# New tables of order for the five engines of a hybrid decoder layer

**Profiler page.** One profiled execution on the slowest core, in us unless ns is written; L12 is line 12 of the kernel. 1 busy time (PEld: TensorE's weight loads), 2 busy tenths in 40 slices (PEclk: granted clock), 3 DMA queues, 4 the chain that ended last, 5 costly groups with the idle time before them and its releaser, 6 DMA issues.

```text
span 1571.0 us, 28032 instructions; the slowest of 8 cores (1568.9 to 1571.0 us)
## 1 busy us (share of the span) xinstructions
PE 1533.0 (98%) x8935; PEld 758.5 (48%) x8935; DVE 1066.2 (68%) x1727; ACT 781.7 (50%) x1381; POOL 226.4 (14%) x321
## 2 busy tenths in 40 slices
PE   5999999999999999999999999999999999999996
PEld 2444444444444655555565654444444444444444
DVE  5985755756686667856656579785687665575568
ACT  4416415315556776775666756644531531531553
POOL 3100100101362222200000000003410100100124
PEclk9999999999999999999999999999999999999998
DMA  9411601604284010132122211475051430430405
GB/s 251 72 28 28 99 1 28 95 1 72 38 205 118 2 21 15 29 55 35 34 42 44 53 28 21 96 146 134 2 81 27 68 54 1 68 54 1 68 1 215
DMA packets 29613, 95.31 MB, mean 61 GB/s; under 512 B 3232, under 2 KB 5408, under 8 KB 26912
## 3 DMA queue, kind: packets, MB, share of 16 engines
q0 software_dynamic: 23472, 65.19, 24.8%
q1 hardware_dynamic: 6000, 28.34, 5.2%
HBM read 133.52 MB, written 16.78 MB: 96 GB/s over the span
## 4 chain that ended last, share of the span: by engine, by line
PE 91%; DVE 3%; POOL 2%; ACT 2%; issue 1%; DMA 1%; DVEq 0%; ACTq 0%; POOLq 0%
PE bank L544 30%; PE bank L569 17%; PE bank L692 10%; PE bank L706 5%; PE bank L826 5%; PE bank L592 5%; PE bank L868 4%; PE bank L852 3%; PE bank L760 2%; PE bank L776 2%; PE bank L622 2%; PE bank L437 2%; PE bank L741 2%; PE bank L490 1%; DMA s_hT<-xT 1%
## 5 line engine op out<-in xcount | busy, mean ns | idle before, releaser
L569 PE MATMUL bank<-s_actT,s_wd 128*128 128x512 bf16 (+1 forms) x1456 | 307.8, 372 | 0.5 <-DVE s_actT L1386 0.5
L1442 DVE SCALAR_TENSOR_TENSOR s_hT<-bank,s_hT 128x512 f32<-128x512 f32 (+1 forms) x264 | 173.3, 672 | 76.7 <-PE bank L569 75.7
L569 PEld LDWEIGHTS bank<-s_actT,s_wd 128*128 128x128 bf16 x1456 | 142.1, 98 | 162.6 <-issue 1.7
L692 PE MATMUL bank<-s_xnT,s_watt 128*128 128x512 bf16 x704 | 165.5, 379 | 0.0
L544 PE MATMUL bank<-s_xnT,s_wsm 128*128 128x512 bf16 x640 | 153.0, 379 | 0.0
L544 PE MATMUL bank<-s_xnT,s_wgu 128*128 128x512 bf16 x640 | 152.7, 379 | 0.0
L544 PE MATMUL bank<-s_xsm,s_wgu 128*128 128x512 bf16 x640 | 152.0, 379 | 0.0
L1576 DVE TENSOR_TENSOR s_tmp<-bank,s_bias 128x512 f32<-128x512 f32 (+1 forms) x200 | 100.8, 550 | 52.0 <-PE bank L741 32.8
L982 ACT ACTIVATE s_ff<-bank 128x512 f32<-128x512 f32 x40 | 23.8, 596 | 224.8 <-PE bank L544 224.8
L1136 ACT ACTIVATE s_pT<-s_tmp 128x512 bf16<-128x512 f32 (+1 forms) x160 | 91.5, 598 | 28.5 <-DVE s_tmp L1576 26.9
L1748 POOL DMA_DIRECT2D s_wgu<-wgu x40 | 21.2, 536 | 550.9 <-PE bank L544 544.3
(11 more groups left out here) (213 smaller groups left out, 2434.4 us busy)
## 6 DMA issues: line engine op xcount, KB each, us to landing
s_wgu<-wgu POOLq DMA_DIRECT2D x44, 512.0 KB, 9.0
s_wd<-wd POOLq DMA_DIRECT2D x44, 256.0 KB, 13.3
s_watt<-watt POOLq DMA_DIRECT2D x33, 256.0 KB, 3.9
hsp<-s_hT SPq DMA_DIRECT2D x4, 2048.0 KB, 14.0
s_hT<-hsp SPq DMA_DIRECT2D x4, 2048.0 KB, 9.5
s_hT<-xT POOLq DMA_DIRECT2D x6, 1024.0 KB, 17.2
outT<-s_hT SPq DMA_DIRECT2D x6, 1024.0 KB, 4.0
s_whg<-whg POOLq DMA_DIRECT2D x8, 512.0 KB, 12.4
```

The source lines that it names most:

```text
L569: i = h.matmul(banks[db][:, 0:hi - lo], lhsT=wd[f][:, jj, m * 128:(m + 1) * 128], rhs=actT[f][:, jj, tt * 512 + lo:tt * 512 + hi], start=j ...
L692: i = h.matmul(banks[proj_bank(n)][:], lhsT=watt_of(k, s_)[:, kc * 128:(kc + 1) * 128], rhs=xnT[:, kc, tsl(tt)], start=kc == 0, stop=kc == 7)
L1442: h.scalar_tensor_tensor(out=x_, in0=banks[db][:, 0:hi - lo], scalar=0.5, in1=x_, op0=ALU.mult, op1=ALU.add).then_inc(s["res"], 1)
```

**Old kernel.**

| | before |
|---|---|
| time, median of 3 runs | 1571.5 us |
| profiled execution, span of the slowest core | 1571.0 us |
| TensorE busy | 1533.0 us (98%) |
| VectorE busy | 1066.2 us (68%) |
| ScalarE busy | 781.7 us (50%) |
| GpSimd busy | 226.4 us (14%) |
| chain that ended last, share of TensorE | 91% |
| bias add of attention (L1576), mean of one | 550 ns |
| exponential of attention (L1136), mean of one | 598 ns |

**Task.**

```python
h = h + 0.5 * _swiglu(_rmsnorm(h, ffn1_norm[l]), ffn1_w_gate_up[l], ffn1_w_down[l])
h = h + _mixer(_rmsnorm(h, mix_norm[l]), w_in[l], lower_bounds[l], hg_out_norm[l],
               w_branch_hg[l], w_branch_att[l], w_out[l])
h = h + 0.5 * _swiglu(_rmsnorm(h, ffn2_norm[l]), ffn2_w_gate_up[l], ffn2_w_down[l])
...
return _rmsnorm(h, final_norm)
```

```python
y_hg = _hgrn2(hg_q, hg_f, hg_i, hg_og, lower_bound, hg_out_norm)
...
merged = (jax.nn.sigmoid(gate_hg) * (y_hg @ w_branch_hg)
          + jax.nn.sigmoid(gate_att) * (y_att @ w_branch_att))
return merged @ w_out
```

**Patch.** The five strings that the program prints the engines' instructions by are replaced. Streams, instructions, waits and buffers are those of before. The number of runs (a letter with its count) goes on TensorE from 673 to 929, on ScalarE from 485 to 673, on VectorE from 565 to 788, on GpSimd from 76 to 102, on SyncE from 5 to 7. The diff, cut to the ends, the end of attention and the two short tables:

```diff
 ORDER_PE = """
-a9 f4 a f a2 f4 a2 f2 a2 h3 f4 a f a3 h a4 f5 h2 a4 h a f3 a3 f3 h f3 h2 f2 h2 f9 h3 f h3 f5 h3 f h4 f5 h5 e f e30 h2 e f
...
-u3 q4 u2 q u2 q6 u2 q4 A2 u A2 u A2 u3 A2 u A2 u2 A u A3 u A4 u4 B2 u2 B5 N4 B2 N2 B5 N B2 N2 B6 N B N2 B7 N5 B7 N3 B7
...
-i5 g7 i7 g5 i5 j11 d2 j10 d2 j14 d2 j5 d12
+a10 f3 a f a f a4 f4 h2 f3 a f a2 h a f3 a4 f h2 f a2 h a h a f2 a4 f h f6 h3 f5 h f5 h2 f h2 f2 h2 f4 h4 f h2 f3 h f2
...
+q3 u q u q2 A3 u2 q4 A u q2 u q2 A q u2 A q A q2 A u2 q u q3 A2 q A q6 u A q2 A q2 A u3 q A u A3 q u q2 u2 q u2 A2 q2
+u2 A u A3 q u A2 q2 u q2 u q A u2 q2 A u q u2 q u q A q2 A2 u q A u2 q2 u A q2 A2 u2 A q2 A2 q A2 u A2 u A2 u A u11 B2
+u2 B6 N3 B N2 B5 N B2 N2 B5 N2 B2 N2 B4 N B N B2 N2 B4 N B N2 B2 N2 B6 N2 B N2 B2 N B5 N3 B5 N B2 N2 B2 N B3 N B2 N2
...
+i2 j7 d j3 d j8 d j d j8 d j5 d j d j d3 j3 d2 j d j d5
 """
 ORDER_DVE = """
-0 a2 x6 a x2 a x3 a x3 a x2 h2 X a x3 a x5 h2 x8 h2 X W X2 f X h X W4 h2 f2 X4 f h 0 h6 f2 W h6 e W2 e22 W e8 h f W e
...
-i2 g i5 g i j g j3 i j4 i j i3 j3 k j4 k3 j3 k4 j2 k3 j4 k j5 k2 j k2 j5 k8 j4 k16
+a 0 a 0 a x5 a x6 a x4 a x h X a h x3 a x5 h2 x8 X W h W h X2 W f X h2 W2 h X f2 X3 W h f h4 X h2 f W f h6 e3 W e5 W2
...
+i3 g3 i7 g2 i2 j i j i j2 i j8 k2 i2 j k j k2 j k j k j2 k3 j k j k2 j2 k j k j3 k j3 k j2 k5 j k3 j3 k j2 k j k14
 """
 ORDER_POOL = """
-l7 a2 l7 a6 f F8 f l F6 f F4 f h b2 h b4 h4 b12 o2 h2 b6 p2 s6 o2 p s3 p s3 p s4 p s5 p s3 p s o3 s4 p2 s4 p s4 p s3 o
-s p s3 p s5 p s4 o3 s3 p s4 A2 o18 A o4 A o3 B12 w2 c3 G2 c21 G2 g G4 g G8 g G6 g d22
+l6 a2 l2 a l4 a4 l a l f F8 f F2 f F6 l f F2 h2 b2 h b h b2 h b13 o2 h p b3 h2 b3 p s3 p s2 o s p s3 p s3 p s5 p s4 p
+s o s3 o p s3 p s5 p o s3 o s p s3 o s3 p s5 p s5 p o s o s3 p o s3 o6 A2 o18 A B A o B w B9 w B c8 G2 c15 G2 c G2 g
+G4 g G4 g G8 g d22
 """
 ORDER_SP = """
-0 y4 o12 w4 k10
+0 y2 o y2 o11 w4 k10
 """
```

More of the change, by code:

```diff
@@ L36 @@
 ORDER_PE = """
[L37 to L46, removed]
@@ L47 @@
-q3 u2 A q2 u A2 u2 q u2 q3 u3 q u q6 u q u3 q11 u3 q4 u3 q3 A q3 u q2 A q u3 q5 u2 q2 u q3 u2 q3 u q A u3 q2 u A q u q
-u3 q4 u2 q u2 q6 u2 q4 A2 u A2 u A2 u3 A2 u A2 u2 A u A3 u A4 u4 B2 u2 B5 N4 B2 N2 B5 N B2 N2 B6 N B N2 B7 N5 B7 N3 B7
-N5 B7 N4 B7 N3 B5 N B2 N4 B7 N3 B6 N B N3 B4 w2 N2 w4 N2 B w16 c2 w16 c g i c i w14 g2 w c2 w11 i6 c2 g2 i4 g3 i2 g2
-i4 g4 i g3 i5 g2 i g3 i5 j2 g j29 i2 j g i3 g7 i4 g4 i4 g3 i3 g7 i3 g i4 g3 i g i2 g2 i2 g i g2 i g4 i7 g5 i5 g j32 g
-i2 g2 i2 g5 i5 g5 i2 g2 i3 g7 i2 g2 i2 g i5 g4 i7 g7 i4 g2 i3 g3 i5 g j32 g i2 g7 i5 g7 i2 g3 i4 g i3 g3 i7 g2 i2 g5
@@ L52 @@
-i5 g7 i7 g5 i5 j11 d2 j10 d2 j14 d2 j5 d12
+a10 f3 a f a f a4 f4 h2 f3 a f a2 h a f3 a4 f h2 f a2 h a h a f2 a4 f h f6 h3 f5 h f5 h2 f h2 f2 h2 f4 h4 f h2 f3 h f2
+h4 f h e31 h2 f e h2 f3 h f3 h2 f h2 f6 h f h2 f h2 f2 h2 f3 h4 f h3 f7 h7 f4 h f2 h2 f h4 f4 h f h4 f e31 h2 e f h2
+f4 h f2 h2 f h2 f4 h f3 h4 f h f2 h f3 h4 f h3 f6 h f h4 f h f3 h f3 h5 f h2 f3 h f h4 e f e30 h2 e f h2 f h f4 h f2
+h2 f4 h f3 h6 f4 h f2 h3 f h2 f3 h f h f3 h7 f5 h3 f2 h4 f4 h f h3 e3 h e8 b e b e9 b e b e p2 e4 p2 e b2 p2 e4 p b q2
@@ new lines @@
+p q2 b p v2 p v2 q v2 q s2 v2 q2 s v2 p s4 p q s q p2 s2 v2 s q p q s4 p v s v q p2 s2 q p s v2 p s4 q2 s v2 p2 s2 v2
+s p v2 q s4 p v s v p2 s2 v2 s q s p s3 p s q v2 q s2 p2 s2 v2 s2 q s q p s p v2 s2 p2 s2 q p2 v s3 v q s v2 p2 s2 q v
+s u s v p s q s2 v p s q v p2 s2 q v s v s q s2 u q p s p q s q p2 s2 v u v s p2 s q s q s2 v2 s q2 p u p s2 q2 v2 s p
+s q2 p s3 v u s v q2 s2 v2 u s q2 v2 s q u s3 p q s v p v s q s u v q s v q s2 u p2 s2 u q s p v q u q p u q u s2 q v
+s2 q u q s2 p s q p u s q u p2 s2 v q2 s v u s q u q p s2 q s u2 q p s q2 u v u q2 s2 v q s q s u2 s2 q s q s u2 q3 u
@@ new lines @@
+q2 u q u q4 u q2 u q u2 q u q3 u q u2 q u q4 u q u q2 u2 q4 u q2 u2 q3 u q3 u q4 u2 q2 u q u q u2 q2 u q2 u2 A u q4 u
+q2 u3 q3 u A q u2 q u q u q4 u q u2 q2 u q2 u q u q u q3 u q3 u q2 u3 q3 u q A q5 u3 q4 u q2 u q2 u2 q4 u q u q u q3 u
+q2 u2 q u q2 u2 q4 u q u2 q3 u2 q2 u q2 u q2 u q u q u q u q3 u q3 u2 q2 u q3 u2 q u q2 u q3 u2 q u q3 u q2 u q u q u2
+q3 u q u q2 A3 u2 q4 A u q2 u q2 A q u2 A q A q2 A u2 q u q3 A2 q A q6 u A q2 A q2 A u3 q A u A3 u q u2 q2 u q2 A2 q2
+u2 A u A3 q u A2 q2 u q2 u q A u2 q2 A u q u2 q u q A q2 A2 u q A u2 q2 u A q2 A2 u2 A q2 A2 q A2 u A2 u A2 u A u11 B2
@@ new lines @@
+u2 B6 N3 B N2 B5 N B2 N2 B5 N2 B2 N2 B4 N B N B2 N2 B4 N B N2 B2 N2 B6 N2 B N2 B2 N B5 N3 B5 N B2 N2 B2 N B3 N B2 N2
+B5 N B N B N2 B5 N B N2 B N2 B2 w B2 N w B w5 N w N w11 c w6 c w12 c w4 c w i w8 i g w3 i w c2 w2 i w8 g3 c i2 c i2 g
+i3 g i g4 i6 g4 i2 g i g i g i2 g3 i g2 i4 j i g j30 i2 g j i g i g3 i g i g2 i2 g4 i g3 i4 g2 i g i g2 i g2 i6 g5 i
+g2 i6 g4 i g2 i3 g i4 g5 i4 g i j32 g i2 g2 i3 g4 i g i2 g4 i g3 i7 g6 i3 g i3 g i g4 i2 g2 i4 g i g2 i g i g i g2 i3
+g2 i g3 i4 j i j g j30 g i2 g4 i g i2 g2 i3 g2 i g4 i g i4 g2 i g i g2 i4 g2 i2 g i g6 i5 g i2 g4 i2 g2 i5 g4 i3 g j
@@ L64 @@
-B65 c7 B2 c12 g c9 g2 c12 g6 i g2 i g6 i3 g6 i3 g2 i4 g9 i3 g i g8 i g6 i4 g5 i3 g3 i g8 i4 g6 i3 g2 i2 g i g7 i2 g8
-i3 g8 i2 g i3 g7 i4 g8 i4 g6 i3 g5 i g5 i3 g8 i3 g i2 g7 i4 g i2 g4 i g5 i g3 i3 g4 i2 g i2 g4 d2 g d48
+a8 02 a4 f a4 f a3 f a3 f a2 f5 h f6 h f h f h f2 h f3 h f h2 f2 h f h f h2 f8 h f6 h3 f3 h f3 h f h2 f4 h f3 h f h f
+h2 f4 h3 f4 h f5 h f h2 f2 h f2 h f h f2 h f4 h f6 h f h3 f7 h f h3 f7 h f h3 f5 h f3 h3 f5 h f h2 f h f h2 f8 h2 f7
+h3 f2 h f5 h f2 h2 f h f7 h4 f3 h f h f3 h f2 h2 f h2 f4 b3 f b21 p b p3 b3 p3 b4 p b2 p b p2 b3 q p2 b2 q v p v p3 v
@@ new lines @@
+p q2 v p2 v s p v s2 p2 q p v p v2 s q p3 s v s v2 p q p3 v3 s p3 s2 q v p2 v p2 v s p3 s2 p3 v p v q v s2 p2 s p v3 q
+p3 v p v s v s2 p3 v q v2 p4 s v p2 s q p s v p4 v q s p u p s2 p2 q p3 v2 u v q p s p2 s2 q p3 v p v2 q s p2 v s2 p q
+v2 p4 q v2 u v s q s2 v q p2 v u p q s v s2 q p4 u q u v2 u v p2 s p q u s2 q p4 q v2 u q v u s p3 u s2 u q p2 u p2 q
+v u v q u v u p s q s2 p q p u2 q v u2 q v u s q s u s u2 q3 u v u q2 u3 q u q u q t u t q u2 t2 q t2 q u t2 q u3 q u
+t q t q u q t3 q u2 q t2 q u t q2 u q u q u3 q2 u2 q2 u3 q2 u4 q u q u q u2 q u q u q u q u q u q u q u2 q u q t u t q
@@ new lines @@
+t2 u q2 u2 t q t q2 u2 t q t u t q u q u t2 u t q t2 q t2 q u2 q2 u3 q2 u q u2 q3 u2 q u q u2 q u q2 u4 q2 u q2 u3 q
+u2 q3 u2 q u2 q u2 t q2 u2 A q2 A t2 u2 q u2 t q u q2 u A t2 q u2 q t A q t q t5 q t2 q t u2 q A q u2 A q u q u q A q
+u2 A q A u2 q u A q u q u3 q u3 q2 A u q u A q u q u3 A2 q2 A u4 A u6 t u2 t u t u2 B u t B2 t3 B t B13 t B2 t2 B6 t2
+B t2 B t B67 c B c2 B c27 g c8 g3 c2 g6 i g2 i2 g3 i g2 i g6 i3 g i g i g i g2 i g5 i g7 i g i2 g3 i g5 i3 g2 i g5 i3
+g3 i g i g i2 g5 i g5 i3 g2 i g3 i2 g i g7 i g i g i g3 i g i g6 i3 g i g7 i g i2 g i g3 i2 g2 i g4 i g2 i g2 i2 g3 i
@@ L66 @@
+g4 i3 g5 i g4 i g2 i2 g2 i g4 i g i2 g3 i g5 i2 g i g2 i2 g3 i g3 i g i2 g2 i g i g3 d50
 """
 ORDER_DVE = """
-0 a2 x6 a x2 a x3 a x3 a x2 h2 X a x3 a x5 h2 x8 h2 X W X2 f X h X W4 h2 f2 X4 f h 0 h6 f2 W h6 e W2 e22 W e8 h f W e
-W5 f3 h4 f h3 f2 h7 f3 h7 f2 W5 f h7 f3 h7 f2 h6 e W4 e10 W4 e9 W e11 h e f W f3 h6 f3 h8 f2 h2 f h3 W h2 f2 W3 f h W
-h6 f3 h4 W h3 f2 h6 e4 W2 e7 W2 e11 W2 e9 h e f W f2 W2 h2 f h5 f3 h6 f h f2 h7 W2 f3 h2 W3 h5 f3 h7 f2 h3 e4 h3 e9 y4
-p e5 y3 e3 y6 e p e3 p e2 y2 e p4 y2 e4 s p y15 p5 s2 v s5 v p2 s5 p v p s2 p s2 o v s5 v s3 p2 o s p3 s2 v s3 p2 s p2
@@ new lines @@
+e23 h W e f3 h3 f h2 W h f h f2 h W2 h W h4 f h f W h f h5 f h f W3 f h W h6 f h f h f h5 W f2 h6 e4 W e2 W e2 W2 e8 W
+e5 W2 e3 W e7 W h e f3 h2 f h5 f3 h6 f h f h f W h3 W h2 W h W f3 h6 W f h f W f h W h6 f2 h6 e8 W e2 W e5 W3 e16 h f
+e f W f h f h3 W2 h f h2 f h2 f h3 f h2 f W f h W h6 f3 h2 W h4 W2 h f2 h4 f h3 f h f e2 h e2 h3 e6 h e4 y2 p y2 e3 y2
+e3 y e y e y p e2 p y p e p4 e y2 e2 y2 e y e2 y e y p2 y p2 y p y13 s3 p v s p2 s4 p o p v s8 p2 v p s p2 s5 v s3 p s
+p3 v p o s8 p2 s p3 v s8 p s v p3 s p s4 v s4 p v p3 s p s4 v s4 p5 s8 u s p3 u p2 s2 v s6 p3 s p2 v s5 u s2 p2 s v p
@@ new lines @@
+u s p2 u s2 u v s4 p s p s v s p2 s u s4 p u s2 u s2 u s2 v s3 p2 s u p s p s u2 p v u s u s u s3 u2 s3 p u p3 u p v
+s4 u2 s u s2 p u p2 u s u3 v p u s2 p u2 s3 u s3 u10 s v u3 s u10 t u3 t u3 t2 u5 t3 u t u47 t u6 t u2 t u4 t2 u2 t u2
+t u3 t u46 A u3 t u5 A u4 A t u2 t4 u t A t A u5 A u5 A u4 A u3 A u10 A u5 A u3 A u Z Y A u Y u Z2 A Z u2 A Y u5 Y u9
+A u6 t Z B u2 Y2 B t B Y2 N2 B Y2 t N Z N B Z B t N Z N B N Z2 B N B N2 B t N B N B t2 Z N B Z3 N2 t Z B N2 B2 N7 Z B2
+N2 Z2 N B N3 Z N2 Z B2 N B N7 B Z B N Z2 N B Z N Z N5 B2 N B N5 Z N B N Z B N2 B N Z2 N Z N3 B N B N5 B N2 B N w N B N
@@ new lines @@
+w N w5 N w N2 w6 z2 w z w z w z N w z w z2 w2 N z w3 z w z w z5 w z w z2 w2 z4 w2 z i3 V i z5 i z3 U i U V3 U g i2 U
+V2 U i V g V g i4 g i V i V U i g2 U i6 U j U j3 U j11 U j9 U j2 U j5 i g j g2 i g i U i3 g i g i g i U i5 g2 i2 g i U
+i3 U i g i U g i U g i3 U i g i3 g i g i5 g2 U i6 j3 U2 j18 U3 j11 g i U g U g2 i5 g U i2 g i g i4 U i2 g2 U g i3 U3
```

(2 more changed lines are left out.)

**After the run.** Run time went up by 1.4%.

| | before | after |
|---|---|---|
| median of all runs | 1571.55 us | 1594.05 us |
| ratio, 95% interval | | 1.0139 [1.0123, 1.0155] |
| profiled execution, slowest core | 1571.0 us | 1592.5 us |
| spans of the eight cores | 1568.9 to 1571.0 us | 1585.9 to 1592.5 us |

The kernel became slower by 1.4%, some 22 us.

A forecast was written before the change was run, and what follows sets the result against it. The prediction took TensorE to bound the kernel, busy 1533.0 of 1571.0 us. It summed 1571.5 + 1 (final norm) + 4 (switches) + 4 (end of attention) - 5 (middle waits) to about 1575 us, 8 times in 10 between 1562 and 1592.

The forecast's parts named there:

- The eleven bare attention steps: End of attention, without the merge's first matmuls as fillers: about 9 us of VectorE against 5 of TensorE, +4 us.
- Small waits in the middle: Middle stages: small waits may give back some 5 us against the added costs.
- A switch between attention's projections and its units: Attention on TensorE: 0.11 us for each switch between projections and units, some 40 more of them, +4 us.
- the worst case: All of TensorE's table: each of 256 extra runs costs 0.11 us, +28, about 1600 us; slower had chance 0.07.
- The loads set the start: First 40 us: 18.2 us of TensorE idle time, set by loads of x and first weights, which no order shortens.
- Two of the final norm's last sixteen pieces: Final norm on VectorE: the new table puts two of sixteen pieces ahead of the last residual adds, 1 us later.

**Why the prediction was wrong.**

The forecast was 1575 us, between 1562 and 1592; the kernel took 1594.05 us. The main cause of the slowdown is the end of attention. The new tables spend the merge's first matmuls earlier, so eleven attention steps follow each other on TensorE with nothing between. Old tables with that stretch alone in the new order are slower by 0.72%, 11 us; the new tables with it put back lose 3.4 us there instead of 11.4. ScalarE's and VectorE's steps of that stretch were exchanged along with TensorE's. Time lost is here a stretch's length less what its matmuls' columns take at full clock.

The largest miss is in the middle stages, which were to give back 5 us and lost about 9 more; the next is the end of attention, put at 4 us, which lost 9.1.

- **The eleven bare attention steps cost 4 us.** The place and the mechanism were right: score steps bound by VectorE's bias adds and ScalarE's exponentials. The size was not: the stretch lost 9.1 us more. The sum held the waits (named ones 1.3 us before, 5.8 after) but not the granted clock, which was 0.50 for 10 us after them; 4.6 us of the difference stand beside it.
- **Small waits in the middle give back 5 us.** This step failed, and it had no row under it. The middle gave back 1.4 us, from 560 to 900 us, and lost 5.8 us where HGRN2 starts and 4.9 us at the merge's end. In the first, a VectorE scan took 3.08 us instead of 1.22 beside GpSimd's adds, and TensorE waited 2.42 us behind it; with that stretch, 430 to 680 us, in the old order on four engines, 3.7 us came back and no scan took over 1.28. The scan was not moved by itself. The second is a merge weight issued behind output weights that are needed later; with those loads moved last, and nothing else, the stretch lost 0.1 to 0.3 us.
- **A switch between attention's projections and its units (scores and value products) costs 0.11 us, 40 more of them 4 us, and at worst all 256 extra runs 28 us.** The price was read rightly, but it belongs to one kind of switch, into and out of the scores, and the new order makes no more of those: TensorE enters the scores 78 times, before 80. Between projections and value products the starts show no cost. From 560 to 900 us the new table makes 347 runs where the old made 254, and TensorE lost 11.7 us instead of 13.1. With the end of attention, the stretch where HGRN2 runs and the late loads put back, and 197 of the 256 extra runs kept, the kernel took about 1579 us. So it is chance that 1594 lies near the 1600 us of the worst case.

- **The loads set the start, and no order changes it.** Right for the first 50 us, 23.5 and 22.9 us lost. But GpSimd now issues the third and fourth gate and up weights between its squares, at 37.3 and 42.3 us instead of about 17, and VectorE's weight sums wait for them; TensorE lost 1.7 us more from 50 to 100 us. The timeline of the kernel after:

```profile
37.28 0.59 POOL L1728 DMA_DIRECT2D s_wgu<-wgu  x1
42.31 0.59 POOL L1728 DMA_DIRECT2D s_wgu<-wgu  x1
...
71.63 0.69 DVE L1416 TENSOR_TENSOR s_wsm<-s_wgu,s_wgu 128x1024 bf16<-128x1024 bf16 x1 [2.09 <-DMA s_wgu<-wgu]
```

- **Two of the final norm's last sixteen pieces move ahead of the last residual adds, 1 us.** The direction was right; the tail lost 1.9 us more. Two of the sixteen did move. The eight pieces before them are also cut by a residual add now, five from 1574.45 us and three from 1578.09, and fourteen of the sixteen, 5.56 us, follow the last add from 1583.23 us.
- **The slowest core.** The sum had one number for all cores. Before, they agreed within 2.1 us; after, within 6.6. Some of the new stalls wait on loads, and they differ by core: the merge's end lost 2.9 to 5.8 us. Mending one stall moved the time by less than it returned to each core: the new tables with the end of attention put back got 8 us back there and 6 in the time.

Not tried: the start, the tail and FFN 2 by themselves. In FFN 2, from 1400 to 1500 us, VectorE waits on the slowest core 4.4 us for a load of gate and up weights, and TensorE loses 2.5; another core waits 5.6 us and loses 3.6, a third shows no such wait and loses 0.8. The old tables had no such wait. That it also costs the up to 6 us seen on single cores of the other runs is argued only.

**What to carry to other kernels.**

On engines that run in a fixed order, keep independent matmuls for the end of a stage, where a chain of small steps over three engines has nothing else to cover it; the order that spent them early here ended with gaps and lost 11 us. Put no load ahead of one that is needed earlier on the same queue, and no step that waits for a load ahead of the one TensorE waits for. Read a nearly full TensorE by columns streamed in each stretch rather than by busy time: busy shares of 98 and 97% hid every one of these losses.

**What the runs showed of the hardware.**

TensorE lost its full clock after short gaps. From 954 to 962 us it was still busy 4.3 of 8 us, with no wait above 2.57 us, and then had 0.50 for 10 us. The wait of 2.42 us near 468 us was followed by 0.50 for 3 to 4 us on seven of the eight cores. A wait of 3.0 us near 1072 us was followed by the same on the slowest core, and on another core, with a wait of the same length, by no fall. At the end of attention, waits so cost about twice their own length: 4.5 us more of waits, 9.1 us more lost. With the fillers back between the attention steps the waits named there were 2.6 us in all, and the clock stayed at 1.00.

A step into attention's score matmuls, whose operands have 64 partitions, cost TensorE 0.10 us and a step out of them 0.11; a step between projections and value products, both with 128, cost nothing that the starts show.
